# Where the dots of the retrieved experts stand among ranking steps and gate units, in a decoder trunk of two layers

**Profile.** The page is one execution under the profiler, slowest core; times in us unless marked ns, Lnnn a source line. Parts: engine busy times, 40 slices in busy tenths (PEclk is TensorE's granted clock), DMA queues, the critical chain, the costliest instruction groups (busy, mean ns, idle before and its releaser), DMA issues.

```text
span 3391.2 us, 47932 instructions
## 1 busy us (share of the span) xinstructions
PE 3309.0 (98%) x18688; PEld 3010.6 (89%) x18688; DVE 1837.0 (54%) x3804; ACT 1389.9 (41%) x2516; POOL 1884.7 (56%) x1079
## 2 busy tenths in 40 slices
PE   7998999998999999999999999999899999999999
PEld 6755789998999988989988888999899999988899
DVE  5535228998776444444431311789977744444443
ACT  3334323335886333333332322333388843333332
POOL 4400536886666555555444554589766664555552
PEclk9957999999999999999999999999999999999999
DMA  3200225886999888888733222378789997988883
GB/s 121 93 7 1 87 86 203 271 291 232 361 355 361 295 306 336 320 325 327 265 112 100 81 92 89 125 267 281 256 317 354 357 355 254 341 325 316 334 337 124
DMA packets 260225, 801.95 MB, mean 236 GB/s; under 512 B 23968, under 2 KB 73120, under 8 KB 259488
## 3 DMA queue, kind: packets, MB, share of 16 engines
q1 hardware_dynamic: 186272, 530.41, 44.5%
q0 software_dynamic: 73728, 268.47, 21.0%
HBM read 699.17 MB, written 99.61 MB: 236 GB/s over the span
## 4 chain that ended last, share of the span: by engine, by line
PE 81%; DVE 14%; issue 2%; DMA 1%; POOL 1%; ACT 1%; ACTq 0%; DVEq 0%; SPq 0%; POOLq 0%
PE banks L251 21%; PE banks L253 20%; PE banks L252 20%; PE banks L1014 5%; PE banks L1050 3%; PE banks L544 2%; PE banks L533 1%; DVE operand_lo L1162 1%; PE banks L266 1%; PE banks L268 1%; PE banks L267 1%; DVE operand_lo L1160 1%; DVE arena L1094 1%; DMA arena<-gate_scratch 1%; DVE gathered_rows L1094 1%
## 5 line engine op out<-in xcount | busy, mean ns | idle before, releaser
L218 POOL TENSOR_TENSOR weights_lo<-raw_ring,weights_hi 128x1024 fp32r<-128x1024 f32 x498 | 1245.9, 2503 | 1073.4 <-ACT weights_hi L212 1072.1
L251 PE MATMUL banks<-operand_hi,weights_hi 128*128 128x384 f32 (+1 forms) x4776 | 1660.7, 348 | 12.8 <-POOL weights_lo L218 9.0
L253 PE MATMUL banks<-operand_hi,weights_lo 128*128 128x384 f32 (+1 forms) x4776 | 1636.3, 343 | 0.0
L252 PE MATMUL banks<-operand_lo,weights_hi 128*128 128x384 f32 (+1 forms) x4776 | 1636.2, 343 | 0.0
L251 PEld LDWEIGHTS banks<-operand_hi,weights_hi 128*128 128x128 f32 x4776 | 899.1, 188 | 98.8 <-issue 63.4
L252 PEld LDWEIGHTS banks<-operand_lo,weights_hi 128*128 128x128 f32 x4776 | 899.0, 188 | 28.5 <-issue 3.6
L253 PEld LDWEIGHTS banks<-operand_hi,weights_lo 128*128 128x128 f32 x4776 | 898.4, 188 | 26.7
L212 ACT CAST weights_hi<-raw_ring 128x1024 fp32r<-128x1024 f32 x624 | 653.4, 1047 | 647.4 <-PE banks L253 585.7
L1243 DVE TENSOR_TENSOR residual<-residual,banks 128x384 f32<-128x384 f32 x256 | 142.0, 555 | 662.0 <-PE banks L253 662.0
L890 ACT ACTIVATE arena<-banks 128x384 f32<-128x384 f32 x256 | 126.1, 493 | 557.7 <-PE banks L253 549.6
L855 ACT CAST operand_hi<-arena 128x384 fp32r<-128x384 f32 x256 | 131.0, 514 | 278.1 <-DVE arena L1213 278.1
(11 more groups left out here) (188 smaller groups left out, 2878.2 us busy)
## 6 DMA issues: line engine op xcount, KB each, us to landing
raw_ring<-weight_tiles SPq DMA_DIRECT2D x624, 512.0 KB, 4.2
gate_scratch<-arena SPq DMA_DIRECT2D x24, 2048.0 KB, 13.3
arena<-gate_scratch SPq DMA_DIRECT2D x128, 384.0 KB, 7.4
hid_scratch<-arena SPq DMA_DIRECT2D x60, 768.0 KB, 7.1
arena<-hid_scratch SPq DMA_DIRECT2D x120, 384.0 KB, 5.9
arena<-up,side POOLq DMA_INDIRECT x146, 7.3
residual<-x_t SPq DMA_DIRECT2D x2, 1024.0 KB, 6.6
arena<-key_t SPq DMA_DIRECT2D x2, 1024.0 KB, 4.8
```

What stands on the lines that cost most here:

```text
L218: eng.tensor_tensor(wl[:, b, :], raw[:, n % RING, :], wh[:, b, :].bitcast(F32), ALU.subtract).then_inc(done, 1)
L251: pe.matmul(out, w_hi, x_hi[:, c, :], start=start and c == 0, stop=False)
L252: pe.matmul(out, w_hi, x_lo[:, c, :], start=False, stop=False)
L253: last = pe.matmul(out, w_lo, x_hi[:, c, :], start=False, stop=stop and c == DC - 1)
```

**Timings so far.**

| | before |
|---|---|
| median of the timed runs | 3392.27 us |
| the profiled execution's own time | 3392.96 us |
| its span | 3391.2 us |
| TensorE busy | 3309.0 us (98%) |
| VectorE busy | 1837.0 us (54%) |
| ScalarE busy | 1389.9 us (41%) |
| GpSimd busy | 1884.7 us (56%) |
| DMA mean | 236 GB/s, 801.95 MB |
| mean granted TensorE clock | 0.974 |

**Reference program.**

```python
def block(xb):                       # 128 tokens; the kernel has 512 in all
    q = (xb @ w_query).reshape(-1, 8, 2, 128)
    sc = jnp.einsum('thpc,hpkc->thpk', q, sub_keys)
    s1, i1 = lax.top_k(sc[:, :, 0], 16)
    s2, i2 = lax.top_k(sc[:, :, 1], 16)
    cand = (s1[..., :, None] + s2[..., None, :]).reshape(-1, 8, 256)
    top, ci = lax.top_k(cand, 16)
    e1 = jnp.take_along_axis(i1, ci // 16, axis=-1)
    e2 = jnp.take_along_axis(i2, ci % 16, axis=-1)
    idx = e1 * 128 + e2
    g = jax.nn.softmax(top, axis=-1)
    hid = jax.nn.gelu(jnp.einsum('td,thkd->thk', xb, expert_down[idx]))
    return jnp.einsum('thk,thkd->td', g * hid, expert_up[idx])
```

**Change tried.** Of the 128 dots of a layer, 38 instead of 44 stand between the ranking's steps, 80 instead of 72 among the gate units, and 10 instead of 12 behind them, all of these before the first gating operations (before, the last four stood behind eight of those). The 48 units are spread over the tiles at 6 units in 5 tiles instead of 8 in 7, so that the last one is at tile 112 instead of 114. What is timed from the last unit (the tail dots, the stores and loads of the gates) moves with it by two tiles.

```diff
         UNIT_FROM = 73
-        UNIT_TILE = [UNIT_FROM + u * 7 // 8 for u in range(UNITS)]
+        UNIT_TILE = [UNIT_FROM + u * 5 // 6 for u in range(UNITS)]
         TURN_TILE = UNIT_FROM - 3
-        ROUTE_DOTS, UNIT_DOTS, TAIL_DOTS = 44, 72, 12
+        ROUTE_DOTS, UNIT_DOTS, TAIL_DOTS = 38, 80, 10
...
                 dot_until(ROUTE_DOTS + UNIT_DOTS * (u + 1) // UNITS)
-            dot_until(P - 4)
+            dot_until(P)
             dve.wait_ge(s.g_scaled, was["g_scaled"] + UNITS)
             dve.memset(side[:, 0:1088], 0.0).then_inc(s.z_cleared, 1)
...
             for j in range(GROUP):
                 gate_slice(0, j)
-            dot_until(P)
             for j in range(GROUP):
                 gated_lo(0, j)
```

**Outcome.** Change in run time: -0.42%.

The changed kernel takes 3374.5 us (median of 6 runs, 3374.17 to 3380.69), the kernel before, run beside it, 3388.86 us (3387.68 to 3393.78): ratio 0.9958, 95% interval 0.9945 to 0.9971, 14.4 us less.

A forecast was written before the change was run, and what follows sets the result against it. TensorE was taken as the bound, busy for 98% of the span, so only its standing or lower-clock time could be won. Sum: 3392 - 16 - 6 + 7 = 3377 us, range 3366 to 3388.

The forecast's parts named there:

- Six dots fewer end the chain 6.9 us earlier: End of the ranking, each layer: six dots fewer at 1.15 us each end VectorE's chain 6.9 us earlier.
- Leave a wait of about 2.4 us: Ranking's last transposes: their 9.34 us wait for VectorE was to shrink to about 2.4 us.
- The shorter stand should also save about 1 us of lowered clock: Behind the ranking's end: TensorE's shorter wait was to save about 1 us of lowered clock as well.
- 3 of these 3.4 us back: End of the down stage, each layer: 3 of TensorE's 3.4 us wait for GpSimd's weight split were to be won.
- At 368 GB/s the 40 tiles last 2% longer: Stretch of the denser units: DMA already full at 368 GB/s, so 40 tiles last 5 us longer, 3.5 counted per layer.
- 16, 6 and -7 us: Both layers: 16 us gained at the ranking's end, 6 at the down stage's end, 7 lost in the denser units.

**Why the prediction came out right in sum and wrong in its terms.**

I had forecast 3377 us (3366 to 3388) from 3392, 15 us less; measured were 3374.5 against 3388.86, 14.4 us less. That the sum came out was luck: three wrongly sized terms cancelled. (The ranking is VectorE's choice of experts, a dot its product of a token with a gathered row, line 1094; a unit makes the gates of 8 tokens; the gates are stored, loaded back, and multiplied in by the gating operations, line 1213, at the end of the down stage, before the up stage can begin. A split is the making of a weight tile's high part by ScalarE or low part by GpSimd.)

**The main cause.** Three quarters of the gain come from the end of the down stage, and are won in full only by two parts of the change together: all dots in front of the gating operations, and the gate loads two tiles earlier. There, the kernel before had two waits side by side that start from the same late gate loads. VectorE's first gating operations stood 21.9 us for them; behind these operations stood four dots; GpSimd stood 7.4 us for one of the dots, and TensorE 3.4 us for the weight split behind GpSimd's gather. Beside that, ScalarE stood for the gating operations with its own weight split behind, which came 8.3 us after the one at 1117.22 us instead of 4.2. In the timelines of the kernel before (start, duration in us, idle time before in brackets):

```profile
1125.48 1.05 ACT L212 CAST weights_hi<-raw_ring 128x1024 fp32r<-128x1024 f32 x1
1129.25 0.94 POOL L956 DMA_INDIRECT arena<-up,side  x1 [7.41 <-DVE side L1094]
1130.21 2.37 POOL L218 TENSOR_TENSOR weights_lo<-raw_ring,weights_hi 128x1024 fp32r<-128x1024 f32 x1
...
1132.32 11.69 DVE L1219 TENSOR_TENSOR operand_lo<-arena,operand_hi 128x384 fp32r<-128x384 f32 x8
1132.72 0.41 PE L251 MATMUL banks<-operand_hi,weights_hi 128*128 128x384 f32 x1 [3.44 <-POOL weights_lo L218]
```

The gather starts only when VectorE's dot is done, the split comes behind it, and with its end at 1132.58 us TensorE goes on. With only the dots moved in front of the gating operations the kernel took 3388.08 us against 3390.68, no measurable gain: GpSimd's wait for the dot was gone, but ScalarE's split still came late (7.0 us after the one before), GpSimd then made its splits in a row, and VectorE's eight low parts of line 1219 still took 12.0 us among them, so that TensorE waited 2.7 us for these in the first layer and 3.6 in the second. In the changed kernel they come in pairs of 1.0 us, and TensorE waits for none:

```profile
1118.17 1.01 DVE L1219 TENSOR_TENSOR operand_lo<-arena,operand_hi 128x384 fp32r<-128x384 f32 x2
```

With only the units spaced closer, so that the gate loads come two tiles earlier, the kernel took 3383.1 us against 3390.68, 7.6 us less. With both, and the dots split as before, it took 3377.79 against 3390.11 us, and the time from the first unit to the up stage fell from 324.4 and 324.8 to 318.5 us in both layers, the same as with the whole change. With the whole change but the last four dots behind the gating operations it took 3398.49 us, slower than before: there TensorE stood 8.4 us for GpSimd's split. The other quarter, 2.0 us per layer, comes from the shorter ranking.

**"Six dots fewer end the chain 6.9 us earlier": mis-sized, it measured 2.0 us.** The dots did cost 1.15 us each, but the other operations of VectorE's chain grew by 4.9 us in the ranking (between 578 and 798 us of the span, the steps of lines 1126, 1153, 1154, 1155, 1160 and 1162 were busy for 56.6 instead of 51.7 us). VectorE and GpSimd hold each other up there. The timeline after, start and duration in us:

```profile
638.19 4.76 POOL L218 TENSOR_TENSOR weights_lo<-raw_ring,weights_hi 128x1024 fp32r<-128x1024 f32 x2
638.54 0.08 DVE L1094 DVE_READ_ACCUMULATOR2_ANT side<- 128x1 f32 x1
638.54 6.57 DVE L1162 TENSOR_TENSOR operand_lo<-operand_lo,side 128x2048 fp32r<-128x2048 f32 x1
643.11 2.83 POOL L942 DMA_INDIRECT arena<-down,side  x1 [0.16 <-issue]
645.15 2.29 DVE L1164 TENSOR_REDUCE arena<-operand_lo 128x128 f32<-128x2048 f32 x1
```

The multiplication of line 1162 takes 2.29 us alone. Started inside two splits of GpSimd that end at 642.95, it ends at 645.11, 2.2 us later; and the gather that GpSimd then starts at 643.11 takes 2.83 instead of 0.95 us and ends 0.8 us after VectorE is through. The Trainium skill, "GPSIMD Engine Reference", section "1. Specifications", says that GpSimd's interface to the on-chip memory is shared with VectorE, with contention for VectorE instructions that run in a two-port mode or have two inputs there. The trace agrees for the two inputs: the multiplications have them and lengthen, and the dots, whose second input lies in the accumulator banks, never took more than 1.225 us. Some casts with one input lengthened too (line 1155 from 0.23 to 2.33 us); whether they ran in such a mode no row shows.

GpSimd also waited longer for dots: 14.0 us in the ranking with 38 dots there, against 2.1 with 44. These waits did not start the longer steps: the reduction of line 1164 at 645.15 us comes 74.7 us after the first gather, where its counterpart before came after 70.4 us, and GpSimd's first wait for a dot ends at 667.47 us. Why the splits fall onto more of VectorE's steps with 38 dots stays open; I moved no gather by itself.

It is also not a fixed rate. With six dots more taken out of the ranking of the changed kernel (32 left, 86 among the units) it took 3353.68 us, and the ranking's transposes began another 8.9 us sooner. The ranking itself ended 11.6 us sooner: 6.9 us for the dots, and the rest goes with the lengthened steps, which shrank again (the steps named above and line 1157 were busy for 52 us, against 57 with 38 dots and 52 with 44). GpSimd waited for no dot in that ranking.

**"Leave a wait of about 2.4 us": it measured 5.1 us,** 4.2 us less than 9.3, though the ranking ended only 2.0 us sooner. TensorE itself came to the place 2.2 us later, counted from the first gather (224.2 instead of 222.0 us): GpSimd's splits were late in the ranking, 2.4 us of TensorE's waits there against 0.9. A shorter wait is no gain where the one who waits has come later.

**"The shorter stand should also save about 1 us of lowered clock": it saved nothing.** This term was put in without a row behind it. After 5.1 us of standing the mean granted clock of the next 16.2 us was 0.83, as after 9.3 us; in the second layer the same stretch took 16.3 us at 0.82 instead of 15.6 at 0.86. Only with no wait at all (32 dots in the ranking) was the clock 1.00, and this stretch then took 13.5 us.

**"3 of these 3.4 us back": mis-sized, it measured 6.3 and 6.8 us.** From the units' last matmul to the up stage's first addition it was 65.8 and 66.2 us before, and 67.8 and 67.7 after, with two tiles of 4.16 us more in it. I took one of TensorE's waits as the price of the place. The 20 us there before had 75 matmuls, the 20 us after 113; a tile of 24 takes 4.16 us (GpSimd's splits, one per tile, start at 1093.52 and 1097.68 us after), so these 38 are 6.6 us. The waits for the split (3.4), for the low part (0.8) and for ScalarE (0.6, which stays) are only part of it: TensorE was busy for 4.3 us more of the 20, and the other 2.3 us are the clock, 0.91 before and 1.00 after.

**"At 368 GB/s the 40 tiles last 2% longer": this step failed.** The units moved 379 GB/s in their second half with TensorE busy all the time, and the tail moved 408. From the first to the last matmul of the units it was 258.6 us before and 250.7 after; two tiles fewer are 2 x 4.16 us, which gives 250.3 us. The denser units cost 0.4 us, not 3.5. A DMA share of 1.01 in the profile had been taken for a limit; it was only what this kernel asked for. The Trainium skill, "DMA: Bandwidth & Descriptors", section "Measured (HBM→SBUF, 128 partitions, SWDGE, issued from GpSimd)", has 425 GB/s for single-core transfers of 16 MB; the highest window of this trace, 413 GB/s over 15 us, lies under that.

So the terms for both layers were 16, 6 and -7 us, and the traces have 4.0 less 0.7, 13.1 and -0.9: 15.5 us, against 15 forecast and 14.4 between the medians.

**What to carry to other kernels.**

Where an in-order engine stands for a late transfer, list everything that stands behind it on every engine: here VectorE's dots and ScalarE's weight splits hung on one load, and taking one of them out from behind it gave nothing measurable until the load came earlier too. Where instructions of two engines lengthen each other, do not price a removed instruction by its own duration alone: a dot of 1.15 us was worth 0.33 us when the ranking went from 44 dots to 38, and over 1.4 us from 38 to 32. And do not take the highest DMA rate that a trace happens to show for the highest there is.

**What the runs showed of the hardware that I had not expected.**

- VectorE steps with two inputs in the on-chip memory and GpSimd's splits and gathers held each other up: in the changed kernel's first ranking a step of 2.29 us took 3.1 to 5.0 us where it met one split and 6.57 where it met two, and a gather of 0.95 us took 2.83.
- The DMA engines' share can read above 1: 1.03 to 1.04 at 408 to 413 GB/s, while 1.00 went with 379. A share near 1 does not say that no more can be moved.
- The clock after a wait of TensorE was no better for 5.1 us of standing (0.83 and 0.82 over the next 16.2 and 16.3 us) than for 9.3 us (0.83 and 0.86 over 16.2 and 15.6 us), and full where it had not stood.
